# Moving pre-computed gated-MLP matmuls between five stages of a two-block transformer kernel

**Profiler page.** The page is one execution under the profiler, slowest core; times in us unless marked ns, Lnnn a source line. Parts: engine busy times, 40 slices in busy tenths (PEclk is TensorE's granted clock), DMA queues, the critical chain, the costliest instruction groups (busy, mean ns, idle before and its releaser), DMA issues. The chain is left out here.

```text
span 3180.8 us, 59082 instructions
## 1 busy us (share of the span) xinstructions
PE 2713.5 (85%) x25857; PEld 1969.9 (62%) x25857; DVE 1075.5 (34%) x2220; ACT 520.5 (16%) x1133; POOL 324.2 (10%) x358
## 2 busy tenths in 40 slices
PE   8999999989999977978776599798899977877775
PEld 7886766678868765444443244588888854444443
DVE  4563337435723222100001321565565422100002
ACT  1001132310011001000000100344444311000001
POOL 1000000000000002111110200232222202111110
PEclk9999999989999997999999799799999987999998
DMA  8684432157855128999998220000000029999994
GB/s 281 227 256 136 128 113 93 47 190 249 267 186 152 47 81 330 395 400 404 401 403 330 79 74 28 9 4 4 3 4 4 4 83 403 404 406 407 407 406 184
DMA packets 297239, 638.61 MB, mean 201 GB/s; under 512 B 29252, under 2 KB 198424, under 8 KB 262437
## 3 DMA queue, kind: packets, MB, share of 16 engines
q1 hardware_dynamic: 254896, 558.44, 47.9%
q10 hardware_dynamic: 30500, 61.96, 5.4%
q0 software_dynamic: 11600, 14.59, 1.4%
HBM read 634.79 MB, written 21.08 MB: 206 GB/s over the span
## 5 line engine op out<-in xcount | busy, mean ns | idle before, releaser
L2431 PE MATMUL bank<-expert_weights,ex_xt 128*64 128x256 f32 x2688 | 312.4, 388 | 92.3 <-DMA expert_weights<-in_moe_w_up_dram 80.0
L2431 PEld LDWEIGHTS bank<-expert_weights,ex_xt 128*64 128x64 f32 x2688 | 215.7, 140 | 203.8 <-issue 135.3
L533 PE MATMUL bank<-u,weights 128*128 128x272 f32 (+1 forms) x1408 | 318.3, 390 | 11.4 <-DVEq L556 11.4
L533 PEld LDWEIGHTS bank<-u,weights 128*128 128x128 f32 x1408 | 270.5, 192 | 59.0 <-DVEq L556 12.0
L2342 DVE TENSOR_TENSOR ex_hidden<-ex_silu,bank 128x256 f32<-128x256 f32 x64 | 27.0, 421 | 596.1 <-ACT ex_silu L2480 596.1
L1340 DVE SCALAR_TENSOR_TENSOR ada_acc<-ada_w,cond,ada_acc 128x512 f32 (+1 forms) x336 | 227.6, 746 | 1.6 <-PEq L505 1.6
L610 PE MATMUL bank<-rw_mixed,weights 128*128 128x512 f32 (+2 forms) x448 | 189.1, 583 | 31.7 <-DVEq L623 28.2
L2431 PE MATMUL bank<-weights,ex_xt 128*64 128x256 f32 x1408 | 168.3, 396 | 37.5 <-DMA weights<-in_moe_w_up_dram 36.1
L2452 PE MATMUL bank<-expert_weights,ex_hidden_turned 128*64 128x512 f32 x672 | 159.4, 618 | 21.7 <-DVE ex_hidden_turned L2345 21.7
L2431 PEld LDWEIGHTS bank<-weights,ex_xt 128*64 128x64 f32 x1408 | 113.5, 143 | 98.7 <-issue 60.9
L610 PEld LDWEIGHTS bank<-rw_mixed,weights 128*128 128x128 f32 (+1 forms) x448 | 84.0, 189 | 137.1 <-issue 135.3
(11 more groups left out here) (592 smaller groups left out, 4208.9 us busy)
## 6 DMA issues: line engine op xcount, KB each, us to landing
expert_weights<-in_moe_w_gate_dram SPq DMA_DIRECT2D x84, 1024.0 KB, 24.3
expert_weights<-in_moe_w_up_dram SPq DMA_DIRECT2D x84, 1024.0 KB, 24.6
expert_weights<-in_moe_w_down_dram SPq DMA_DIRECT2D x84, 1024.0 KB, 24.5
ada_w<-in_ada_w_dram ACTq DMA_DIRECT2D x24, 2048.0 KB, 9.3
weights<-in_moe_w_gate_dram SPq DMA_DIRECT2D x44, 1024.0 KB, 24.2
weights<-in_moe_w_up_dram SPq DMA_DIRECT2D x44, 1024.0 KB, 24.2
weights<-in_moe_w_down_dram SPq DMA_DIRECT2D x44, 1024.0 KB, 24.5
weights<-in_ga_w_in_dram SPq DMA_DIRECT2D x32, 1024.0 KB, 5.6
```

The costliest lines, as they stand in the source:

```text
L533: last = nc.tensor.matmul(k.bank[b + side * NB][:, 0:N], w[:, f, c * P:(c + 1) * P], rhs[:, f, 0:N], start=(f == 5), stop=(f == 4))
L2431: last = nc.tensor.matmul(half_cols(k.bank[2 + side], t), xt[:, s, f * SLOTS:(f + 1) * SLOTS], w[:, q * 512 + t * 256:q * 512 + t * 256 + ...
```

**Timings so far.**

- time, median of 3 runs: 3191.16 us (3182.76 to 3200.61)
- time of the profiled execution: 3182.76 us
- its span in the trace: 3180.8 us
- mean granted clock of TensorE: 0.948
- busy share TensorE / VectorE / ScalarE / GpSimd: 85% / 34% / 16% / 10%
- fqn to the end of attention: from 361.5 us to 618.96 us of the span

**Computes.**

```python
def gmlp_mixer(h, w_in, b_in, ln_g, ln_b, w_s, b_s, w_out, b_out):
    z = jax.nn.gelu(h @ w_in + b_in, approximate=False)   # h: 256 x 1024, w_in: 1024 x 4096
    u, v = jnp.split(z, 2, axis=-1)                       # 2048 columns each
    v = layernorm(v, ln_g, ln_b, LN_EPS)
    v = v.reshape(bsz, n // CHUNK, CHUNK, GMLP_GROUPS, GMLP_GROUP_CH)
    v = jnp.einsum('gpq,bcqgd->bcpgd', w_s, v) + b_s.T[:, :, None]
    return (u * v.reshape(bsz, n, GMLP_WIDTH)) @ w_out + b_out

def hybrid_mixer(u, ...):                                 # in the first block
    proj = u @ w_in
    # norms of the heads and latent vectors, expansion to heads, rope, attention over 16 heads
    return o @ w_out
```

**Change tried.** The same 32 units are computed, in another distribution. fqn and fkn take 3 v units each in place of 4, expand 6 in place of 4 (one ahead of each of its first six heads, in place of one ahead of every other head). mla keeps 6 u units with a more even interleaving, and its first matmul is now one of its own sums. rope takes 4 u units in place of 5, without the 8 pieces at its end, and attention 6 in place of 5: 8 pieces over every six of its first 30 steps, then 8 more, where there were 8 in the first three steps and one in each of the other 32. Banks, the widths of the Gelu instructions, their partial sums and the steps at which ScalarE takes u units out follow these numbers.

```diff
--- before.py
+++ after.py
@@ -780,7 +780,7 @@
         squared, summed, meaned, rooted, vdone = (k.sem(f"{name}_{n}") for n in (
             "squared", "summed", "meaned", "rooted", "vdone"))
         block = ctx.enter_context(nc.Block())
-        block.sync(lambda sp: ahead.feed_v(sp, 4))
+        block.sync(lambda sp: ahead.feed_v(sp, 3))
 
         @block.scalar
         def _(act):
@@ -803,7 +803,7 @@
                     pe.wait_ge(meaned, c - 3)
                 nc.tensor.matmul(k.bank[c % 4][0:rows, 0:N], ones[0:rows, 0:rows], sq[0:rows, c % 2, :],
                                  start=True, stop=True).then_inc(summed, 1)
-            ahead.v_pieces(pe, 4 * DC - 2 * heads)
+            ahead.v_pieces(pe, 3 * DC - 2 * heads)
 
         @block.vector
         def _(dve):
@@ -825,8 +825,8 @@
                 nc.vector.scalar_tensor_tensor(out=dst[0:rows, c, t0:t0 + N], in0=src[0:rows, c, t0:t0 + N],
                                                scalar=gain[0:rows, 0:1], in1=rr[0:rows, c, :],
                                                op0=ALU.mult, op1=ALU.mult)
-            for _ in range(3):
-                ahead.keep_v(dve)
+            ahead.keep_v(dve)
+            ahead.keep_v(dve)
 
 
 def row_norm_stage(k, name, sides, of, gates, width, ahead):
@@ -875,16 +875,14 @@
 
         @block.tensor
         def _(pe):
-            ahead.u_pieces(pe, 4)
             for n, (src, dst, r, gain, factor, t0, N) in enumerate(sides):
                 for c in range(chunks):
                     i = n * chunks + c
                     pe.wait_ge(squared, i + 1)
                     nc.tensor.matmul(k.bank[n][0:HEADS, 0:N], of[0:r, c, :], sq[0:r, i % 4, 0:N],
                                      start=(c == 0), stop=(c == chunks - 1)).then_inc(summed, 1)
-                    if i % 2 == 1:
-                        ahead.u_pieces(pe, 2)
-            ahead.u_pieces(pe, 6)
+                    ahead.u_pieces(pe, 1)
+            ahead.u_pieces(pe, 8)
             pe.wait_ge(spread, 1)
             for n, (src, dst, r, gain, factor, t0, N) in enumerate(sides):
                 pe.wait_ge(scaled, n + 1)
@@ -894,8 +892,7 @@
                         pe.wait_ge(applied, i - 3)
                     nc.tensor.matmul(k.bank[2 + i % 4][0:r, 0:N], to[:, c, 0:r], stat[:, n, 2, 0:N],
                                      start=True, stop=True).then_inc(sent, 1)
-                    if i % 2 == 1:
-                        ahead.u_pieces(pe, 3 if i < 12 else 2)
+                    ahead.u_pieces(pe, 1 + i % 2)
 
         @block.vector
         def _(dve):
@@ -961,7 +958,7 @@
 
         @block.sync
         def _(sp):
-            ahead.feed_v(sp, 4)
+            ahead.feed_v(sp, 6)
             sp.wait_ge(made, HEADS * per_head)
             sp.wait_ge(vmade, 3)
             for j in range(2):
@@ -984,12 +981,11 @@
                 last.then_inc(vmade, 1)
 
             for h in range(HEADS):
-                if h % 2 == 0:
+                if h < 6:
                     ahead.v_pieces(pe, DC)
-                if h == 0:
-                    k.stream.wait(pe, seg, 0, 0)
-                    k.stream.wait(pe, seg, 0, 1)
-                if h < 6:
+                    if h == 0:
+                        k.stream.wait(pe, seg, 0, 0)
+                        k.stream.wait(pe, seg, 0, 1)
                     values(h)
                 for side in range(2):
                     n = h * per_head + side
@@ -1021,13 +1017,11 @@
         def _(act):
             ahead.gelu_first(act)
             for h in range(6):
-                if h % 2 == 0:
-                    ahead.gelu_unit(act)
+                ahead.gelu_unit(act)
                 (t0, n), half = TT[h % 3], h // 3
                 act.wait_ge(vmade, h + 1)
                 nc.scalar.activation(vm[0:n, h % 3, half * 512:half * 512 + 512], k.bank[4 + h % 2][0:n, :], ACT.Copy)\
                     .then_inc(vemptied, 1)
-            ahead.gelu_unit(act)
 
         @block.gpsimd
         def _(pool):
@@ -1065,9 +1059,7 @@
                     pe.wait_ge(sdone, n - 3)
                 nc.tensor.matmul(k.bank[n % 4][0:QK, 0:TA], k.rope_turn[0:QK, 0:QK], x[0:QK, h, :],
                                  start=True, stop=True).then_inc(turned, 1)
-                if n % 2 == 1:
-                    ahead.u_pieces(pe, 4)
-            ahead.u_pieces(pe, 8)
+                ahead.u_pieces(pe, 2)
 
         @block.scalar
         def _(act):
@@ -1078,7 +1070,7 @@
             nc.scalar.activation(g[:, 1, :], g[:, 1, :], ACT.Exp, scale=-1.0).then_inc(adone, 1)
             act.wait_ge(adone, 2)
             nc.scalar.activation(g[:, 1, :], g[:, 1, :], ACT.Ln, bias=1.0).then_inc(adone, 1)
-            for _ in range(5):
+            for _ in range(4):
                 ahead.keep_u_scalar(act)
 
         @block.vector
@@ -1179,7 +1171,7 @@
             for u in range(U + 3):
                 if u < U:
                     scores(u)
-                ahead.u_pieces(pe, (3, 3, 2)[u] if u < 3 else 1)
+                ahead.u_pieces(pe, (2, 1, 1, 2, 1, 1)[u % 6] if u < 30 else (2, 2, 1, 1, 2)[u - 30])
                 if 2 <= u < U + 2:
                     turn(u - 2)
                 if u >= 3:
@@ -1234,7 +1226,7 @@
                         act.wait_ge(turned, u - 2)
                     nc.scalar.activation(pr[:, u % 3, 0:K], k.bank[u % 2][:, 0:K], ACT.Exp, bias=st[:, u % 4, 0:1],
                                          accum_out=st[:, u % 4, 1:2]).then_inc(powered, 1)
-                if u % 8 == 2:
+                if u % 6 == 5:
                     ahead.keep_u_scalar(act)
                 if 9 <= u < 13:
                     ahead.keep_turned(act, u - 9)
@@ -1460,7 +1452,7 @@
             self.k.stream.start_number(sp, self.k.seg["cu"].first + j + RING)
 
     def v_bank(self, n):
-        return self.k.bank[4 + n % 4 if n < 12 else 6 + n % 2][:, 0:256]
+        return self.k.bank[4 + n % 4 if n < 10 else 6 + n % 2][:, 0:256]
 
     def v_pieces(self, pe, count):
 
@@ -1472,7 +1464,7 @@
             if f == 0:
                 if t == 0:
                     k.stream.wait(pe, k.seg["cv"], j // RING, j % RING)
-                if n >= 12:
+                if n >= 10:
                     pe.wait_ge(self.v_kept, n - 1)
                 elif n >= 4:
                     pe.wait_ge(self.v_kept, n - 3)
@@ -1496,22 +1488,22 @@
     def gelu_first(self, act):
 
         for t in range(2):
-            self.k.nc.scalar.activation(self.v[:, t, 0:1536], self.v[:, t, 0:1536], ACT.Gelu,
+            self.k.nc.scalar.activation(self.v[:, t, 0:1280], self.v[:, t, 0:1280], ACT.Gelu,
                                         accum_out=self.st[:, t, 0:1]).then_inc(self.v_active, 1)
 
     def gelu_unit(self, act):
 
-        n = 12 + self.v_act
+        n = 10 + self.v_act
         j, t = divmod(n, 2)
         self.v_act += 1
         act.wait_ge(self.v_kept, n + 1)
         self.k.nc.scalar.activation(self.v[:, t, j * 256:(j + 1) * 256], self.v[:, t, j * 256:(j + 1) * 256], ACT.Gelu,
-                                    accum_out=self.st[:, t, j - 5:j - 4]).then_inc(self.v_active, 1)
+                                    accum_out=self.st[:, t, j - 4:j - 3]).then_inc(self.v_active, 1)
 
     def v_center(self, dve):
 
         nc, st = self.k.nc, self.st
-        nc.vector.tensor_reduce(st[:, :, 5:6], st[:, :, 0:3], AX.X, ALU.add).then_inc(self.v_centered, 1)
+        nc.vector.tensor_reduce(st[:, :, 5:6], st[:, :, 0:4], AX.X, ALU.add).then_inc(self.v_centered, 1)
         dve.wait_ge(self.v_centered, 1)
         nc.vector.tensor_scalar(st[:, :, 6], st[:, :, 5], -1.0 / GW, None, ALU.mult).then_inc(self.v_centered, 1)
 
@@ -1568,7 +1560,7 @@
                                                op0=ALU.mult, op1=ALU.add).then_inc(self.v_normed, 1)
 
     def u_bank(self, m):
-        return self.k.bank[6 + m % 2 if m < 11 else 7][:, 0:SEQ]
+        return self.k.bank[6 + m % 2 if m < 10 else 7][:, 0:SEQ]
 
     def u_pieces(self, pe, count):
 
@@ -1580,7 +1572,7 @@
             if f == 0:
                 if c == 0:
                     k.stream.wait(pe, k.seg["cu"], j // RING, j % RING)
-                if m >= 11:
+                if m >= 10:
                     pe.wait_ge(self.u_moved, m)
                 elif m >= 2:
                     pe.wait_ge(self.u_moved, m - 1)
```

**Outcome.** Slower: a run takes 0.70% more time than it did.

The changed kernel takes 3216.7 us (median of 7 runs, 3200.86 to 3226.69) against 3191.51 us; the ratio is 1.0070, 95% interval 1.0043 to 1.0097. It is slower by 25 us by the medians where 8 were forecast, and above the range of 3186 to 3211. The 16 executions on record spread over 31 us, and their times tend to go with the mean clock that TensorE was granted, as a share of its full clock: the fastest, of 3195.86 us, had 0.948, those of 3226.69 and 3226.76 us had 0.937 and 0.940. The profiled execution is the last of these (span 3225.0 us), so it shows more loss than the median.

A forecast was written before the change was run, and what follows sets the result against it. With no matmul added or removed, only TensorE's idle time could be won or lost. Terms -2.8 - 0.5 + 7 + 0.7 + 2.9 + 1 summed to +8.3 us (+0.26%), giving 3199 us, range 3186 to 3211.

The forecast's parts named there:

- mla now starts on a square from ScalarE instead of with free pieces, about +0.7: Start of mla: the first matmul now waits for a square from ScalarE, where free pieces stood; about +0.7 us.
- Together -2.8: fqn and fkn: each loses a unit, but VectorE's own work then ends the stage; together -2.8 us.
- +7: expand: bound by TensorE, 31.58 of 33.06 us busy; two more units cost 2 x 3.5 = +7 us.
- about -0.5: End of rope: loses 3.5 us of matmuls, but VectorE's chain runs without a gap nearly to the stage's end; about -0.5 us.
- attention's +2.9: Later part of attention, TensorE fully busy: nine more pieces at 0.43 us, less about 1 us of gaps, make +2.9.
- The stall for b_s: Attention: the b_s table, loaded later behind a weight tile on the same queue, likely stalls its first use about 1 us.
- The strongest way to the slower side: Attention: b_s stall holds the chain 4 us, single u bank waits add 0.2 us at each of 25 steps; 3208 us.

**Why the prediction was wrong: mla was costed at full clock, and at the old pitch.**

The measured outcome is +25 us (3216.7 against 3191.51, ratio 1.0070), where +8 was forecast. Its main cause is the new interleaving in mla, the stage that was thought nearly neutral. mla computes 16 sums, narrow matmuls whose weights are 96 rows by 8 columns, and pieces of u stand between them. Before, four pieces came first, then two sums and two pieces in turn; now the stage starts with a sum, and one sum and one piece follow each other. Put into the kernel before, by itself, this interleaving cost 16.9 us, 0.50% (3208.39 us, interval 0.31 to 0.68%). With mla's sums interleaved as before and the rest of the change kept, the kernel took 3200.77 us, 15.9 less than the changed kernel and 0.31% over the kernel before. That this is close to the forecast is in part luck: its profile has costs that no term of the forecast names (cq, the second half of mla, the start of attention) and lacks the stall that one term names.

- **The step that failed: "mla now starts on a square from ScalarE instead of with free pieces, about +0.7".** The wait itself was right: TensorE's idle time ahead of mla went from 1.48 to 2.29 us. What the step left out is the clock. Soon after that gap the granted clock fell to half, 1.2 GHz, and in the profiled execution it stayed there for more than 30 us, although TensorE was busy all the time: the sums and their pieces took 31.77 us at a mean clock of 0.52. When throwaway matmuls filled the start of the stage, the same instructions took 18.10 us at 1.00, and the nine pieces behind them 4.15 in place of 6.00. So the fall was worth 13.67 + 1.85 = 15.5 of the 20.6 us that mla grew by in that execution, which is the slowest on record.
- **Gap and pattern act together.** In the kernel before, mla's leading pieces moved behind its sums, so that the gap is 2.29 us, cost 0.09% (interval -0.01 to 0.19%): the clock fell and was back some 3.5 us later, with two sums and two pieces in turn. The even interleaving with the leading pieces kept cost 0.13% (0.04 to 0.23%) with no fall in mla. Both together cost 0.50%. Whether it is the length of the gap that counts, or that narrow sums and not full pieces stand behind it, no run parts for mla; ahead of cq and fkn half clock also followed gaps of about 3 us with full pieces behind them. How long the clock stays down differs from one execution to the next, and each kernel was profiled once: with one sum and one piece in turn it came back after some 10 us in one kernel, still within that alternation, and after more than 30 us, during a run of nine pieces, in another. Why it stays down was not settled.
- **A second cost that was not seen: changing between sums and pieces, which lengthens the pitch, the time from one start to the next.** At full clock, without any fall, mla with the even interleaving took 46.84 us in place of 41.31. A sum and a piece take 1.16 us when they alternate singly and 1.01 us when two sums and two pieces alternate. The forecast took a more even order of the same matmuls to be free.
- **"Together -2.8" for fqn and fkn and "+7" for expand were right in size, but the idle time that the moved units leave was not costed.** fqn and fkn became 1.44 and 1.61 us shorter, since VectorE's own chain ends them; expand became 7.0 us longer, without the later start of mla. The move of the v units alone took 3198.19 us (6.7 us more by the medians; ratio 1.0013, interval 1.0000 to 1.0027) where 4.2 us follow from these terms. It leaves TensorE idle for about 3 us ahead of fkn and of cq, about 1 us before. In the five profiled kernels that have this move, half clock followed in fkn three times (2.9 us longer) and in cq four times (1.7 us longer; the changed kernel is one of these).
- **rope and attention: "about -0.5" was -1.08, VectorE's chain being the end of the stage; attention's +2.9 can't be read under the clock's falls.** Without the pieces at rope's end TensorE is idle for 3.20 us ahead of attention, 0.82 before. In all four profiled kernels with this part of the change attention's first 5 us ran at a clock of 0.50 to 0.66, in the five without it at 1.00. Attention took 107.7 to 110.3 us in the four; it took 102.4 in the kernel before, but also 102.3 (twice), 108.4 and 112.7 us in kernels that left it as it was. No run changed rope and attention alone; the kernel with all of the change but mla's sums took 2.6 us more than the move of the v units alone, within their uncertainty.
- **The stall for b_s did not come.** The load was issued at 580.9, landed in 8.5 us, at about 589.4, and the first use at 589.5 had no wait ahead of it. That is a margin of about 0.1 us in one execution, in which attention had run at half clock for a part of the time. The forecast's 4.7 to 7.7 us were the landings of two tables; b_s itself was the 4.7.
- The strongest way to the slower side was named as this stall and waits for the one u bank, for 3208 us. The time did go to that side, by another mechanism: neither the stall nor a wait for the u bank is among TensorE's and VectorE's listed waits in attention.

That moved work was the main loss is ruled out, since the interleaving alone, with every unit in its old stage, cost two thirds of it (16.9 of 25 us by the medians). The clock's part can be given for single stretches, but not as one number for the median, as falls also come in attention where nothing was changed. In the profiled execution of the kernel before with the new interleaving alone, mla was 9.7 us longer and attention 10.3, though attention's code is the old one; whether the second follows from the first is open.

**What to carry to other kernels.**

Cost a reordering of matmuls by the pitch of each kind of neighbour in the trace, not by their number: filler that alternates singly with narrow matmuls took 1.16 us for a pair where blocks of two took 1.01. Put dense work first in a stage, where the engine has just idled: with four pieces, or four throwaway matmuls, at the head of mla its clock did not fall in any of the six profiles, and the wait for the first operand was covered too. Before moving work out of the end of a stage, look at what TensorE then waits for: here such moves left gaps of about 3 us ahead of three other stages. And read the granted clock beside the busy share in each stretch: a stage that is busy throughout can run at half clock, and a mean over 3 ms hides 32 us of it.

**What the runs showed of the hardware that was not expected.**

A fully busy TensorE stayed at half clock: 6.00 of 6.00 us busy at 0.50, in the middle of a stretch of 31.77 us at 0.52, while narrow sums (96 rows by 8 columns) alternated with full pieces. The full clock returned during a run of nine pieces. In another kernel with the same gap of 2.29 us and the same alternation it returned after some 10 us, and with the same gap and blocks of two within some 3.5 us. The Trainium skill, "TensorE: Matmul & The Clock Gate", Part 1, says that activity releases the throttle; in this stretch TensorE was busy and the throttle was not released, by the trace.

In the stages that the change touches, falls of the clock followed right behind idle times of 2.3 to 3.2 us, though not every time. By the profiles of nine kernels: 2.29 us ahead of mla's sums, three of three; 3.20 us ahead of attention, four of four; 2.8 to 2.9 us ahead of cq, four of five; 3.00 us ahead of fkn, three of five; 1.48 us ahead of mla's pieces or of throwaway matmuls, none of six.

Adding work made a kernel faster by the medians: four throwaway matmuls (1.90 us) at the start of mla went with 3206.94 us in place of 3216.7, with intervals of the ratios that overlap (1.0037 to 1.0063 and 1.0043 to 1.0097).
